# Modulation steps of a two-model kernel: three portions in the state-space layer, six in the recurrent layer

## What was changed

`ADA_SSM` is 3 instead of 4. Eight steps leave the state-space layer: the single one after `local(0)`, one of two at two places in each of the rounds 0, 1 and 2, and one of two ahead of `turned_back(3)`. ACT copies its rows in rounds 1, 2 and 3 alone, and POOL no longer stores one between the block forms of rounds 0 and 1. The recurrent layer has 48 steps for six portions: the last two rounds, not only the last, have two steps in each of their eight places, and ACT copies a row in level 1 of both. POOL stores six rows there. The bytes loaded, the matmuls and the arithmetic are the same; `ada_s` has 24 chunks and `ada_r` 48.

```diff
@@ -29,7 +29,7 @@
 SLOT = 16 * P
 PART = 8 * P
 ADA = DEPTH2 * 9 * D // 2048
-ADA_SSM = 4
+ADA_SSM = 3
 TAIL_ROOM = 26880
 NEG = -1e30
 NSEL, ROWS = 17, 32
@@ -839,7 +839,6 @@
             u_read(k - 1)
         u_read(KT - 1)
         toeplitz(0)
-        ada_pool(m, ada, 1)
         toeplitz(1)
         for i in range(3):
             if i:
@@ -946,7 +945,6 @@
         ada_tensor(m, ada, 1)
         inputs_turned(0)
         local(0)
-        ada_tensor(m, ada, 1)
         for i in range(3):
             turn_b(i + 1)
             ada_tensor(m, ada, 2)
@@ -955,16 +953,16 @@
             turned_in(i)
             ada_tensor(m, ada, 2)
             inputs(i + 1)
-            ada_tensor(m, ada, 2)
+            ada_tensor(m, ada, 1)
             inputs_turned(i + 1)
             turned_back(i)
-            ada_tensor(m, ada, 2)
+            ada_tensor(m, ada, 1)
             local(i + 1)
             ada_tensor(m, ada, 1)
             outputs(i)
         outputs_turned(2)
         turned_in(3)
-        ada_tensor(m, ada, 2)
+        ada_tensor(m, ada, 1)
         turned_back(3)
         outputs(3)
         outputs_turned(3)
@@ -1053,7 +1051,8 @@
             if i:
                 act.wait_ge(*s.y_done.at(i))
             act.copy(flat(ZB), bank[4][:, :]).then_inc(*s.zc.up())
-            ada_scalar(m, ada, 1)
+            if i:
+                ada_scalar(m, ada, 1)
             if i < 3:
                 leave_local(i + 1)
             act.wait_ge(*s.y_done.at(i + 1))
@@ -1321,7 +1320,7 @@
     def pooled():
         pool.wait_ge(*m.finished.all())
         pool.dma_start(masks, t["r_masks"][:, :]).then_inc(*s.masks.up())
-        ada_pool(m, ada, ROUNDS + 1)
+        ada_pool(m, ada, ADA - ADA_SSM)
 
     def tensor():
         w = m.take(cl)
@@ -1416,7 +1415,7 @@
                 if lv == 0:
                     pe.wait_ge(*s.tok.at(4 * i + 4))
                 if lv < 4:
-                    ada_tensor(m, ada, 1 if more else 2)
+                    ada_tensor(m, ada, 1 if i < 2 else 2)
                 if lv == 2 and more:
                     keys_norm(i + 1)
                 if lv == 4:
@@ -1559,7 +1558,7 @@
                     act.copy(flat(YY[:, 4 * b:4 * b + 4, :]), bank[4 + b][:, :]).then_inc(*s.yy.up())
                 if lv == 1 and more:
                     keys_square(i + 1)
-                if lv == 1 and not more:
+                if lv == 1 and i >= 2:
                     ada_scalar(m, ada, 1)
                 if lv == 2 and i:
                     out_root(i - 1)
```

## What the kernel has to compute

```python
for i in range(DEPTH):                      # first model: kinds 0, 1, 2, 0
    y = (short_conv_mixer, s5_mixer, rwkv7_mixer)[i % 3](x, ...)
    r = DN_ALPHA * x + y
    r = r + (p[i] @ ple_proj[i]) * jax.nn.sigmoid(r @ ple_gate[i])
    x = layer_norm(r, ln_g[i], ln_b[i])
for l in range(DEPTH_2):                    # second model: two layers
    mod_x = jnp.split(jax.nn.silu(c) @ ada_w[l] + ada_b[l], N_MOD, axis=-1)
    mod_c = jnp.split(jax.nn.silu(c_ctx)[None, :] @ ada_w[l] + ada_b[l], N_MOD, axis=-1)
    ...
```

## The kernel as it stood

| what | before |
|---|---|
| median of 3 runs | 3368.69 us (3367.66 to 3372.3) |
| the profiled execution's own time | 3372.18 us |
| its span in the trace | 3370.8 us |
| busy: PE, PEld, DVE, ACT, POOL | 3015.4, 2481.0, 1635.8, 1005.6, 84.7 us |
| mean granted TensorE clock | 0.938 |
| modulation steps in the state-space layer | from 258.5 to 368.5 us of the span |
| modulation steps in the recurrent layer | from 662.6 to 915.5 us of the span |

### One profiled run, no edit

The page is one execution under the profiler, slowest core; times in us unless marked ns, Lnnn a source line. Parts: engine busy times, 40 slices in busy tenths (PEclk is TensorE's granted clock), DMA queues, the critical chain, the costliest instruction groups (busy, mean ns, idle before and its releaser), DMA issues.

```text
span 3370.8 us, 43018 instructions
## 1 busy us (share of the span) xinstructions
PE 3015.4 (89%) x18450; PEld 2481.0 (74%) x18450; DVE 1635.8 (49%) x2634; ACT 1005.6 (30%) x1598; POOL 84.7 (3%) x131
## 2 busy tenths in 40 slices
PE   6898789899978889999987899999999999886898
PEld 6884478677678868887734578887888778773898
DVE  4686272367666653333344343324333243775554
ACT  3322231122234342222225332223222223323433
POOL 0012100000000000000000000000000000000000
PEclk9999889799989989999969999999999999887899
DMA  5459633343524422223200022222222233000343
GB/s 189 163 166 305 216 125 137 106 142 129 201 91 150 155 92 96 96 86 130 81 25 1 19 82 98 83 95 91 98 100 81 98 107 132 25 29 1 113 168 133
DMA packets 63646, 373.67 MB, mean 111 GB/s; under 512 B 11336, under 2 KB 12840, under 8 KB 28576
## 3 DMA queue, kind: packets, MB, share of 16 engines
q1 hardware_dynamic: 53744, 350.77, 29.8%
q0 software_dynamic: 7376, 19.62, 2.1%
q10 hardware_dynamic: 2336, 0.52, 0.1%
HBM read 365.16 MB, written 3.29 MB: 109 GB/s over the span
## 4 chain that ended last, share of the span: by engine, by line
PE 79%; DVE 13%; DMA 4%; ACT 3%; issue 1%; POOL 0%; DVEq 0%; ACTq 0%; POOLq 0%
PE psum L282 18%; PE psum L284 17%; PE psum L283 17%; PE psum L1358 3%; DMA ring<-in_ada_s 2%; PE psum L2302 2%; DVE w_lo L269 2%; PE psum L2798 2%; PE psum L2791 1%; PE psum L299 1%; PE psum L721 1%; PE psum L2325 1%; PE psum L300 1%; PE psum L301 1%; DVE st L2357 1%
## 5 line engine op out<-in xcount | busy, mean ns | idle before, releaser
L269 DVE TENSOR_TENSOR w_lo<-ring,w_hi 128x1024 fp32r<-128x1024 f32 (+3 forms) x527 | 571.0, 1093 | 707.3 <-ACT w_hi L261 706.0
L282 PE MATMUL psum<-x_hi,w_hi 128*128 128x512 f32 (+1 forms) x2448 | 834.2, 341 | 40.4 <-DVE w_lo L269 34.6
L283 PE MATMUL psum<-x_lo,w_hi 128*128 128x512 f32 (+1 forms) x2448 | 826.2, 337 | 0.0
L284 PE MATMUL psum<-x_hi,w_lo 128*128 128x512 f32 (+1 forms) x2448 | 826.1, 337 | 0.0
L261 ACT CAST w_hi<-ring 128x1024 fp32r<-128x1024 f32 (+3 forms) x527 | 490.4, 942 | 857.1 <-PE psum L284 755.4
L282 PEld LDWEIGHTS psum<-x_hi,w_hi 128*128 128x128 f32 x2448 | 465.2, 190 | 101.7 <-DVE w_lo L269 40.0
L284 PEld LDWEIGHTS psum<-x_hi,w_lo 128*128 128x128 f32 x2448 | 465.5, 190 | 49.5
L283 PEld LDWEIGHTS psum<-x_lo,w_hi 128*128 128x128 f32 x2448 | 465.5, 190 | 49.4
L282 PE MATMUL psum<-u_hi,w_hi 128*128 128x512 f32 (+1 forms) x704 | 258.8, 368 | 3.1 <-DVE w_lo L269 3.0
L284 PE MATMUL psum<-u_hi,w_lo 128*128 128x512 f32 (+1 forms) x704 | 255.3, 363 | 0.0
L283 PE MATMUL psum<-u_lo,w_hi 128*128 128x512 f32 (+1 forms) x704 | 255.2, 363 | 0.0
(11 more groups left out here) (553 smaller groups left out, 3984.1 us busy)
## 6 DMA issues: line engine op xcount, KB each, us to landing
ring<-in_ada_r SPq DMA_DIRECT2D x40, 1024.0 KB, 5.0
ring<-in_conv_in SPq DMA_DIRECT2D x32, 1024.0 KB, 4.9
ring<-in_ada_s SPq DMA_DIRECT2D x32, 1024.0 KB, 10.6
ring<-in_f00a SPq DMA_DIRECT2D x22, 1024.0 KB, 4.9
ring<-in_f01a SPq DMA_DIRECT2D x22, 1024.0 KB, 4.9
ring<-in_f10a SPq DMA_DIRECT2D x22, 1024.0 KB, 4.9
ring<-in_f11a SPq DMA_DIRECT2D x22, 1024.0 KB, 4.9
ring<-in_ple SPq DMA_DIRECT2D x32, 640.0 KB, 3.9
```

The source lines that it names most:

```text
L269: dve.tensor_tensor(fr(lo[:, 0:w]), self.ring[:, c % NS, at:at + w], hi[:, 0:w], SUB).then_inc(*self.lo_done.up())
L282: pe.matmul(out, wh, xh, start=start and k == 0, stop=False)
L283: pe.matmul(out, wh, xl, start=False, stop=False)
L284: mm = pe.matmul(out, wl, xh, start=False, stop=stop and end)
```

## Expected

It took chunk loads to bound the state-space stretch and PE the recurrent layer. Chunks -19.6, eighth step -0.9 and round 2 +8.3 gave -12.2 us, a median of 3356.5, in a range of 3343 to 3367.

## Timing with the edit

The kernel needs nearly the same time, 0.31% less.

The changed kernel takes 3360.53 us (median of 10 runs, 3352.91 to 3362.26) beside 3370.23 us for the kernel before (10 runs, 3367.66 to 3373.09). The ratio is 0.9969, 95% interval [0.9959, 0.9978]: 10.4 us less, between 7.4 and 13.8. The forecast was 3356.5 in a range of 3343 to 3367, so sign and range held and the time itself was 4.0 us too low: by the medians the gain is 9.7 us and not 12.2, and the kernel before has a median of 3370.23 over ten runs where the forecast started from 3368.69 over three. The profiled execution took 3361.94 us, with a span of 3360.5.

A forecast was written before the change was run, and what follows sets the result against it.

The forecast's parts named there:

- Loads bound the layer: State-space layer, 258 to 361 us: chunk loads are the bound, DMA share 1.00, with PE waiting at steps for chunks.
- Seven chunks at 2.8 us and the eighth step at 0.9: State-space layer: seven chunk loads fewer ahead of the last awaited chunk give 19.6 us, the eighth step's PE time 0.9.
- lower bound: State-space chunk price at the undisturbed load rate: 2.52 us each, 17.6 us for seven.
- upper one: State-space chunk price at the mean pace between two waiting steps: 3.54 us each, 24.8 us for seven.
- Room for the `glu` loads: End of the state-space layer, 361 to 387 us: fewer chunk loads let `glu` loads come earlier, put at nothing.
- DVE and PE let the chain follow: State-space stretch: with 59.72 us of DVE work and 79.89 of PE, nothing forbids shortening 103 us to 83.
- Round 2 costs 8.3 us: Recurrent layer, round 2's inversion: doubled steps add 8.3 us, modelled on round 3; bounds 6.9 to 15.5.
- The sum: Whole kernel: -19.6 - 0.9 + 8.3 = -12.2 us against the profiled execution's 3372.2, expected median 3356.5.
- More gain: Rival, chance 0.12: every state-space chunk gives 3.54 us and clock losses behind waits go too, 24 us, 3344.7.
- Less gain, POOL's chain: Rival, chance 0.20: POOL's sequence of results and block forms sets the state-space pace; gain 5.8 us, 3362.9.
- Slower because the blocks land at the same times: Rival, chance 0.08: state-space rounds 0 to 2 can't move, leaving round 2's cost of +8.3 us, 3377.0.
- the signs: Profile checks: last state-space step 20 us earlier, `glu` near 367, chunk waits below half, round 2 about 46 us, round 3 unchanged.

The follow-up runs named there:

- e5: Kernel before with the changed 24 state-space steps multiplying data already in the layer's input, nothing loaded, copied or stored for them; four portions left out: 3332.65 us, ratio 0.9887.
- e1: State-space half of the change alone: three portions there, recurrent layer as in the kernel before with five, one portion left out: 3350.77 us, ratio 0.9947.
- e7: Changed kernel, but ACT instead of POOL issues the writes of the results of rounds 0 to 2: 3357.53 us, ratio 0.9961.
- e8: Changed kernel, but SP starts the `glu` loads only when round 3's block forms have landed: 3356.37 us, ratio 0.9965.
- e9: Changed kernel, but SP instead of POOL issues round 3's block forms, ahead of the `glu` loads: 3361.03 us, ratio 0.9966.
- e2: Recurrent half alone: kernel before with round 2 doubled, six portions there, the sixth repeating the first; four state-space portions kept: 3380.66 us, ratio 1.0035.
- e3: Kernel before with two state-space portions (16 chunks, one step in each place), recurrent layer unchanged, two portions left out: 3338.59 us, ratio 0.9910.
- e11: Changed kernel taken further: one state-space portion (8 chunks), eight recurrent portions with all four rounds doubled, nothing left out: 3349.72 us, ratio 0.9942.
- e4: Kernel before without any modulation step, load, row copy or store in the state-space layer; recurrent layer unchanged, four portions left out: 3330.12 us, ratio 0.9883.
- e6: Changed kernel taken one portion further: two state-space portions (16 chunks), seven recurrent portions with rounds 1 to 3 doubled: 3354.03 us, ratio 0.9958.

## Afterwards

### Why the prediction was right, and where it was off

**Loads bound the layer.** Right. Waits for chunks fell from 21.7 to 9.5 us, PE waits for none at 16 chunks, and e5 shows the steps without their loads at 2.5 us beside some 18 with them.

**Seven chunks at 2.8 us and the eighth step at 0.9.** The sum said 20.5 us, and the last step starts 18.7 us earlier after the first. The lower bound was 7 x 2.52 + 0.9 = 18.5: the 2 us that were added on top, for the half of POOL's disturbance that would fall behind the last awaited chunk, were a mis-sized term. That the one trace agrees with it to 0.2 us is luck: over the five traces with these 24 steps (after, e1, e7, e8, e9) the stretch took 89.1 to 90.7 us, over the two with 32 steps (before, e2) 107.3 and 108.1, so the gain is 16.6 to 19.0 us; all of it lies nearer to the lower bound than to the 24.8 + 0.9 of the upper one. The Trainium skill (DMA: Bandwidth & Descriptors, section Queues, rings and completion order) has each DMA engine take turns between the queues that have work, packet by packet. The prediction worked out 2.52 us a chunk and nothing more from it, and on this term the traces agree.

**Room for the `glu` loads: "I put this at nothing: the same four `glu` loads run beside it".** This step failed. The same loads ran there, but they lay otherwise to the other transfers: 8.9 us ahead of the last blocks instead of 5.0, with the return of round 1's results 4.7 us ahead instead of 16.8. From the last block's issue to the outputs it took 12.3 us instead of 8.5, and the stretch from last step to `glu` grew from 20.62 to 22.87 us. e8 shows that the loads beside the blocks make them late (the last one lands 5.8 us after its issue without them and 12.7 with them). e8 and e9 show why moving one transfer doesn't give the time back: take the blocks out of the way and the results' return is late instead, with `glu` within 2.4 us of the same place. So of 18.7 us gained at the last step 16.5 arrive at `glu`, where the forecast had 20.5.

**DVE and PE let the chain follow.** Right down to 24 chunks and beyond: `glu` comes 15.7 us earlier still in e3 with 16, and another 10.3 us in e11 with 8. The floor of the layer's own work, at 346.25 in e4, is reached at eight.

**Round 2 costs 8.3 us.** The mechanism was right, with round 3 as its model, and the size near: 7.4 us in the inversion, 7.7 in e2, 6.9 to 8.6 over nine traces. Waits for chunks in it were 0.7 us instead of 1.4. Not in the sum was that the stretch behind it runs at a granted clock between 0.81 and 1.00 in different traces. In the changed kernel's trace it adds 1.6 us, in e2's 4.5, in five others it takes 1.6 off; over the nine it adds nothing.

**The sum.** By the profiled executions, -10.3 us where -12.2 was forecast: 4.0 us less at `glu`, 1.3 us gained ahead of the first step, 0.9 us less for the inversion, 1.6 us more behind it, and -1.5 us over the other stretches. By the medians of the study the halves are -19.2 (e1) and +10.7 (e2), -8.5 together beside -9.7 for the whole, so they add up within what runs vary.

**The rivals.** More gain, 3344.7: fell; a chunk is worth about the undisturbed rate, and the granted clock in the stretch stayed at 0.88. Less gain, POOL's chain, 3362.9: its time is nearer to the measured 3360.5 than its mechanism deserves. The rounds were not held to POOL's pace at 24 chunks: the blocks of round 3 were issued 1.1 us behind the last copy they need. That its time is near is luck. Its mechanism comes true one portion further: at 16 chunks POOL's wait for the results' write holds the last blocks back by 5.2 us (e3) and 7.0 us (e6). Slower because the blocks land at the same times: fell. The outputs of round 3 moved from 375.81 to 359.36 with the steps, since the blocks are issued when the local kernels are copied.

Of the signs, the last step came 18.7 us earlier where some 20 was said, the chunk waits were 9.5 us where below 10.9 was said, round 2's inversion 44.89 us where about 46 was said, round 3 the same 44.81 us, and `glu` at 369.40 where 367 was said.

### What to carry to other kernels

A step with a load in a stretch whose DMA engines are full can cost the load's time and not its own: here some 18 us against 2.5 us for 24 of them. Move such steps to where the DMA share is low and PE is the bound, pay their own time there, and go on until the full stretch stops moving; among the kernels measured that point lay at eight chunks and not at the 24 of this change, though the times of the kernels with 16 and 8 chunks can't be told apart. When such a stretch gets shorter, look at its tail before counting the gain: transfers that were apart come together, and at 24 chunks giving one of them priority only made another one late. And look again at each step: PE stopped waiting for loads at 16 chunks, and the chain of results on POOL, which held the last blocks back by 1.1 us at 24, held them by 5 to 7 us there.

### What the runs showed of the hardware

Small transfers in POOL's queue land late beside 1 MB loads. The DMA issues of the kernel after, 345 to 360 us (KB each, us from issue to landing):

```profile
t<-t POOLq DMA_DIRECT2D x1, 64.0 KB, 9.5
t<-t POOLq DMA_DIRECT2D x1, 48.0 KB, 10.1
t<-t POOLq DMA_DIRECT2D x1, 32.0 KB, 11.3
t<-t POOLq DMA_DIRECT2D x1, 16.0 KB, 12.7
```

The smallest, issued last, took longest, and the results' return of 2 x 128 KB took 11.88 us in e8, beside the `glu` loads. The same 16 KB block landed 9.0 us after its issue in the kernel before. In traces where next to no ring loads ran beside it, it took 8.1 us (e6), 7.0 (e11), 6.5 (e4) and 5.8 (e8).

The granted clock of one and the same stretch of instructions, between round 2's inversion and round 3, was 0.81, 0.90, 0.95 or 1.00 in the traces of this study, and the stretch took 38.89 to 32.86 us accordingly. PE is busy for 83 to 86% of it in all of them, in short groups behind DVE. This is 6 us of a kernel whose runs vary by 9 us (3352.91 to 3362.26), in one stretch of many. A change of a few us can't be judged from one trace of this kernel: the landmarks ahead of such stretches tell it better than the time.
